# A two-layer decoder step: the opening of each layer reordered around the first normalisation

## The edit

The first block now loads, in this order: the identity, the gains of both layers, x (sample, then the prompt in two halves of the channels), the layer's first weight slab, and then the rest of the constants, the mask and the page tables. It also squares four of the eight tiles of x (ACT), adds them up (DVE), and multiplies six tiles of x by their gains into `ocT` (POOL). For the second layer the same squares, products and slab load stand in the last block of the first layer. In the layer, the first two `rgx` tiles are projected from `ocT`, that is from x without its roots; the column sums and the spreading of the roots stand behind the first tile and in the middle of the second; DVE multiplies these two tiles by the roots as it evacuates them, and then makes `hT`. The gate products run three tiles behind the projections where they ran two behind. The reciprocal in `scale` is gone, since 2 tanh / (1 + tanh) is replaced by (1 + a squared) tanh, with a square more on ACT. The loop over the layers is unrolled.

```diff
@@ first block
-            sp.dma_start(con[:, :], C["con"]).then_inc(sem("io_moved"), 16)
+            got = sem("x_in")
+            sp.dma_start(con[:, 0:P], C["con"][:, 0:P]).then_inc(got, 16)
+            sp.dma_start(gain_rows[0:L * KT, :], A["norm_mix_g"].rearrange("l (a n) -> (l a) n", n=P)).then_inc(got, 16)
+            sp.dma_start(xr[0:NB, NT, :], A["x_sample"][:, 0, :]).then_inc(got, 16)
+            for half in range(2):
+                cs = slice(half * 512, half * 512 + 512)
+                sp.dma_start(xr[:, 0:NT, cs], A["x_prompt"][0][:, cs].rearrange("(t p) n -> p t n", p=P)
+                             ).then_inc((got, sem("win_moved"))[half], 16)
+            load_first(sp, 0, sem("io_moved"))
+            sp.dma_start(con[:, P:], C["con"][:, P:]).then_inc(sem("io_moved"), 16)
...
-            sp.dma_start(xr[:, 0:NT, :], A["x_prompt"][0].rearrange("(t p) n -> p t n", p=P)).then_inc(sem("io_moved"), 16)
-            sp.dma_start(xr[0:NB, NT, :], A["x_sample"][:, 0, :]).then_inc(sem("io_moved"), 16)
+            sp.wait_ge(sem("io_moved"), 64)
...
+        @block.scalar
+        def _(act):
+            for k in range(EARLY_SQ):
+                act.wait_ge(sem("io_copied"), k + 2)
+                act.activation(hT[:, k, :], xT[:, k, :], ACT.Square).then_inc(sem("io_sq"), 1)
+
+        @block.gpsimd
+        def _(pool):
+            for k in range(EARLY_XG):
+                pool.wait_ge(sem("io_copied"), k + 2)
+                with_gain(pool, 0, k)
...
-    with nc.Fori(0, L) as l:
+    for l in range(L):
...
@@ first block of a layer, PE
-                norm_pe(pe, "mix", ms0)
...
-                spread_roots_pe(pe, "mix")
...
+                            if nm == "rgx" and n == 0:
+                                proj_T(pe, (nm, n), column, ocT, made=(lambda n_: since_start("io_sq", n_), 1 - EARLY_XG))
+                                norm_pe(pe, "mix", ms0)
+                            elif nm == "rgx" and n == 1:
+                                proj_T(pe, (nm, n), column, ocT, between=lambda: spread_roots_pe(pe, "mix"))
+                                turn_parameters()
+                            else:
+                                proj_T(pe, (nm, n), column, hT, made=(lambda n_: normed("mix", "h", n_), 1) if nm == "rgx" and n == 2 else None)
+                            if nm == "rgx" and n >= 3:
+                                gates(n - 3)
+                            if nm == "rgy" and n < 3:
+                                gates(5 + n)
@@ ACT
+                    own(act.activation(AC[:, n, :], TR[n % 2], ACT.Exp, scale=pk[:, 6, n:n + 1],
+                                       bias=pk[:, 6, n:n + 1]))
+                    act.activation(TR[n % 2], AC[:, n, :], ACT.Square).then_inc(sem("rg_a"), 1)
+
+                for n in range(2, KT):
                     evac_x(n)
-                    if n >= 2:
-                        gate_tanh(n - 2)
-                gate_tanh(6)
+                    if n >= 3:
+                        gate_tanh(n - 3)
+                gate_tanh(5)
@@ DVE
+                own(dve.tensor_copy(ROOTS, norm_roots(dve, own, "mix")))
+                def evac_rooted(n):
+                    wait_proj(dve, ("rgx", n))
+                    dve.tensor_tensor(two(XP[n][:, 3:3 + TA]), both(proj_pair(("rgx", n))), two(ROOTS), ALU.mult
+                                      ).then_inc(sem("proj_read_act"), 1)
+                evac_rooted(0)
+                for k in range(KT):
+                    dve.tensor_tensor(hT[:, k, :], ocT[:, k, :], ROOTS, ALU.mult).then_inc(sem("norm_h"), 1)
+                evac_rooted(1)
...
-                    own(dve.tensor_scalar(TX[n % 2], DN[n % 2], 1.0, None, ALU.add))
-                    own(dve.reciprocal(TX[n % 2], TX[n % 2]))
-                    dve.scalar_tensor_tensor(VB[:, n, :], DN[n % 2], 2.0, TX[n % 2], ALU.mult,
+                    dve.scalar_tensor_tensor(VB[:, n, :], TR[n % 2], 1.0, DN[n % 2], ALU.add,
                                              ALU.mult).then_inc(sem("rg_v"), 1)
@@ last block of a layer
             def _(sp):
                 loads_of_phase(sp, 5, l)
+                if l + 1 < L:
+                    slot_sem, landed = slab_ready(names[-NSLOT])
+                    sp.wait_ge(*slab_used(names[-NSLOT]))
+                    load_first(sp, l + 1, slot_sem)
+                    sp.wait_ge(slot_sem, landed + 16)
+
+            @block.gpsimd
+            def _(pool):
+                if l + 1 < L:
+                    wait_proj(pool, ("fd", 1, 8, 1))
+                    for k in range(EARLY_XG):
+                        if k in (0, 4):
+                            pool.wait_ge(*sums_done(NTH["fd", k // 4, 16, 1 - k // 4], "C21"))
+                        with_gain(pool, l + 1, k)
...
+                        if q == NTH["fd", 1, 0, 1] and l + 1 < L:
+                            act.wait_ge(*sums_done(NTH["fd", 0, 16, 1], "C21"))
+                            for k_ in range(EARLY_SQ):
+                                act.activation(hT[:, k_, :], xT[:, k_, :], ACT.Square).then_inc(sem("norm_sq"), 1)
```

More of the change, by code:

```diff
@@ L53 @@
 NPR = 88
+MIXG = NPR
 CC, _at = {}, 0
@@ L272, in build @@
     names = list(SLABS)
+    FIRST = names[0]
+    assert len(names) % NSLOT == 0
     TILES = tiles_of_layer()
@@ L288, in slab_ready @@
         i = names.index(name)
-        return sem(f"slab_in{i % NSLOT}"), 16 * sum(pieces(n) for n in names[i % NSLOT:i + 1:NSLOT])
+        return sem(f"slab_in{i % NSLOT}"), 16 * sum(pieces(n) for n in names[i % NSLOT:i + 1:NSLOT] if n != FIRST)
     def slab_used(name):
@@ L348, in loads_of_phase, with load_first @@
         for n in names[ahead[ph]:ahead[ph + 1]]:
-            load_slab(eng, n, l)
+            if n != FIRST:
+                load_slab(eng, n, l)
+    def load_first(eng, l, done):
+        t, r0, rt, c0, w = SLABS[FIRST]
+        src = A[t][l][r0 * P:(r0 + rt) * P, c0:c0 + w]
+        eng.dma_start(slab_view(FIRST), src.rearrange("(k p) n -> p k n", p=P)).then_inc(done, 16)
     def proj_pair(key):
@@ L367, in wait_proj, with proj_T @@
         eng.wait_ge(sem("proj_done"), TI[key] + 1)
-    def proj_T(pe, key, lhs, rhs, nk=KT, m=P, made=None):
+    def proj_T(pe, key, lhs, rhs, nk=KT, m=P, made=None, between=None):
         wait_proj_bank(pe, key)
@@ L374, in proj_T @@
             for k in range(nk):
-                if made and half == 0:
-                    pe.wait_ge(sem(made), k + 1)
+                if made and half == 0 and made[1] + k > 0:
+                    pe.wait_ge(*made[0](made[1] + k))
                 last = pe.matmul(pair[o][0:m, half, 0:HA], lhs(k), rhs[:, k, half * HA:(half + 1) * HA],
                                  start=(k == 0), stop=(k == nk - 1))
+            if between and half == 0:
+                between()
         last.then_inc(sem("proj_done"), 1)
@@ L615, in build, with with_gain @@
     page_rows = NB // 2
+    gain_rows = arena[:, 8 * DM:8 * DM + P]
+    EARLY_SQ, EARLY_XG = 4, 6
+    def with_gain(eng, l, k):
+        return eng.tensor_scalar(ocT[:, k, :], xT[:, k, :], par[:, MIXG + KT * l + k:MIXG + KT * l + k + 1], None, ALU.mult)
     with nc.Block() as block:
@@ L629, in _ @@
                          .to_broadcast([P, NB * NPG])).then_inc(sem("pages_in"), 16)
-            sp.dma_start(xr[:, 0:NT, :], A["x_prompt"][0].rearrange("(t p) n -> p t n", p=P)).then_inc(sem("io_moved"), 16)
-            sp.dma_start(xr[0:NB, NT, :], A["x_sample"][:, 0, :]).then_inc(sem("io_moved"), 16)
+            sp.wait_ge(sem("io_moved"), 64)
         @block.tensor
         def _(pe):
-            pe.wait_ge(sem("io_moved"), 80)
+            pe.wait_ge(sem("x_in"), 64)
+            pe.transpose(bank[7][:, 0:L * KT], gain_rows[0:L * KT, :], ident[0:L * KT, 0:L * KT]).then_inc(sem("io_turned"), 1)
             for k in range(KT):
-                if k >= 4:
-                    pe.wait_ge(sem("io_copied"), k - 3)
+                if k == 4:
+                    pe.wait_ge(sem("win_moved"), 16)
+                if k >= 3:
+                    pe.wait_ge(sem("io_copied"), k - 2)
                 for tt in range(NT):
@@ L642, in _ @@
                              ident[0:NB, 0:NB]).then_inc(sem("io_turned"), 1)
+        @block.scalar
[8 more added lines that the diff above has]
+                with_gain(pool, 0, k)
         @block.vector
         def _(dve):
+            own = Own(dve, sem("io_sum"), [0])
+            dve.wait_ge(sem("io_turned"), 1)
+            dve.tensor_copy(par[:, MIXG:MIXG + L * KT], bank[7][:, 0:L * KT]).then_inc(sem("io_copied"), 1)
             for k in range(KT):
-                dve.wait_ge(sem("io_turned"), k + 1)
+                dve.wait_ge(sem("io_turned"), k + 2)
                 dve.tensor_copy(xT[:, k, 0:T], bank[k % 4][:, :])
                 dve.tensor_copy(xT[:, k, T:TA], bank[4 + k % 4][:, 0:NB]).then_inc(sem("io_copied"), 1)
+            for k in range(1, EARLY_SQ):
+                dve.wait_ge(sem("io_sq"), k + 1)
```

(108 more changed lines are left out.)

## What the kernel has to compute

```python
def rms_norm(x, g):
    xf = x.astype(jnp.float32)
    y = xf * lax.rsqrt(jnp.mean(xf * xf, axis=-1, keepdims=True) + EPS)
    return (y * g.astype(jnp.float32)).astype(x.dtype)

def rglru(x, h0, w_a, b_a, w_x, b_x, lam):
    ...
    rec = jax.nn.sigmoid(jnp.einsum('btnc,ncd->btnd', xb, w_a.astype(f32)).reshape(B, T, C) + b_a.astype(f32))
    inp = jax.nn.sigmoid(jnp.einsum('btnc,ncd->btnd', xb, w_x.astype(f32)).reshape(B, T, C) + b_x.astype(f32))
    log_a = -RG_C * rec * jax.nn.softplus(-lam.astype(f32))
    a = jnp.exp(log_a)
    u = jnp.sqrt(-jnp.expm1(2.0 * log_a)) * (inp * xf)
    ...

def layer_forward(x, lw, nsa_fn, conv_buf, h0, s0):
    h = rms_norm(x, lw['norm_mix'])
    (rg_y, rg_x, ...) = split_cols(h @ lw['w_in'])
    xc, conv_new = causal_conv(rg_x, conv_buf, lw['rg_conv_w'], lw['rg_conv_b'])
    hr, h_last = rglru(xc, h0, ...)
    o_a = jax.nn.gelu(rg_y) * hr
    ...
    h = rms_norm(x, lw['norm_ffn'])
    x = x + (jax.nn.silu(h @ lw['w_ffn_gate']) * (h @ lw['w_ffn_up'])) @ lw['w_ffn_down']
```

## The kernel as it stood

| | |
|---|---|
| median of 3 runs | 3641.92 us (3641.07 to 3644.6) |
| profiled execution, own time | 3634.31 us |
| profiled execution, span | 3632.3 us |
| PE busy | 3393.8 us, 93% |
| PE weight load busy | 2624.6 us, 72% |
| DVE busy | 1904.2 us, 52% |
| ACT busy | 781.4 us, 22% |
| POOL (GpSimd) busy | 328.5 us, 9% |
| PE's idle time until the transposes of x (L640), first layer | 21.4 us |
| PE's idle time until the column sums (L666), first layer | 11.8 us |
| PE's idle time until the column sums (L666), second layer | 15.7 us |

### Profiler output for the unedited kernel

The page is one execution under the profiler, slowest core; times in us unless marked ns, Lnnn a source line. Parts: engine busy times, 40 slices in busy tenths (PEclk is TensorE's granted clock), DMA queues, the critical chain, the costliest instruction groups (busy, mean ns, idle before and its releaser), DMA issues. The chain is left out here.

```text
span 3632.3 us, 46782 instructions
## 1 busy us (share of the span) xinstructions
PE 3393.8 (93%) x17624; PEld 2624.6 (72%) x17624; DVE 1904.2 (52%) x4059; ACT 781.4 (22%) x1602; POOL 328.5 (9%) x440
## 2 busy tenths in 40 slices
PE   6999898989879998999989998999898899989999
PEld 5876756655558887888868676565555688878887
DVE  4714634557445555555566155245663455555555
ACT  2313322146300001000033233321562000010000
POOL 0000011024510000000000000200345000000000
PEclk8999998989989999999989999989899999999999
DMA  4121183220542331222132212812206422322131
GB/s 153 38 84 48 55 241 105 78 108 1 181 133 93 93 93 47 93 81 99 41 108 71 74 50 90 226 65 79 102 1 205 144 81 73 108 72 74 67 113 41
DMA packets 217821, 337.07 MB, mean 93 GB/s; under 512 B 56486, under 2 KB 116626, under 8 KB 212858
## 3 DMA queue, kind: packets, MB, share of 16 engines
q1 hardware_dynamic: 198010, 276.27, 23.6%
q0 software_dynamic: 10176, 48.77, 4.0%
q10 hardware_dynamic: 9408, 8.98, 0.8%
HBM read 313.63 MB, written 37.10 MB: 97 GB/s over the span
## 5 line engine op out<-in xcount | busy, mean ns | idle before, releaser
L377 PE MATMUL pair<-hT,ring 128*128 128x260 f32 (+1 forms) x2112 | 484.2, 391 | 7.8 <-ACT obT L1194 5.9
L377 PEld LDWEIGHTS pair<-hT,ring 128*128 128x128 f32 (+1 forms) x2112 | 408.3, 194 | 77.6 <-issue 8.3
L560 DVE TENSOR_TENSOR arena<-arena,pair 128x260 f32<-128x260 f32 x490 | 188.8, 422 | 397.8 <-PE pair L492 396.7
L492 PE MATMUL pair<-oaT,arena 128*128 128x260 f32 x1248 | 298.3, 382 | 0.0
L392 PE MATMUL pair<-ring,hT 128*128 128x512 f32 x640 | 278.7, 593 | 1.0 <-PEq L1444 1.0
L492 PE MATMUL pair<-hT,ring 128*128 128x260 f32 x1088 | 259.6, 393 | 6.7 <-DVE hT L718 3.8
L492 PEld LDWEIGHTS pair<-oaT,arena 128*128 128x128 f32 x1248 | 237.1, 190 | 36.4
L492 PE MATMUL pair<-hT,arena 128*128 128x260 f32 x1088 | 260.8, 383 | 1.2 <-DVE hT L521 1.2
L492 PEld LDWEIGHTS pair<-hT,ring 128*128 128x128 f32 x1088 | 212.5, 196 | 42.2 <-issue 5.2
L492 PEld LDWEIGHTS pair<-hT,arena 128*128 128x128 f32 x1088 | 206.6, 190 | 33.6 <-issue 2.0
L392 PEld LDWEIGHTS pair<-ring,hT 128*128 128x128 f32 x640 | 120.3, 190 | 146.2 <-issue 145.8
(11 more groups left out here) (421 smaller groups left out, 5017.5 us busy)
## 6 DMA issues: line engine op xcount, KB each, us to landing
ring<-in_w_in_dram SPq DMA_DIRECT2D x38, 2048.0 KB, 8.3
ring<-in_w_ffn_gate_dram SPq DMA_DIRECT2D x10, 2048.0 KB, 7.8
ring<-in_w_ffn_up_dram SPq DMA_DIRECT2D x10, 2048.0 KB, 7.8
ring<-in_w_ffn_down_dram SPq DMA_DIRECT2D x8, 2048.0 KB, 7.9
out_s_win_kv_dram<-in_cache_win_kv_dram SPq DMA_DIRECT2D x2, 8176.0 KB
ring<-in_state_gla_dram SPq DMA_DIRECT2D x8, 1024.0 KB
out_s_gla_dram<-ring SPq DMA_DIRECT2D x16, 512.0 KB, 3.0
ring<-in_w_in_dram SPq DMA_DIRECT2D x64, 128.0 KB, 3.3
```

The costliest lines, as they stand in the source:

```text
L377: last = pe.matmul(pair[o][0:m, half, 0:HA], lhs(k), rhs[:, k, half * HA:(half + 1) * HA], start=(k == 0), stop=(k == nk - 1))
L492: last = pe.matmul(step_bank(q, prod), a[:, k, :], b[:, k, :], start=(k == 0), stop=(k == kh - 1))
L560: dve.tensor_tensor(dst, a, step_bank(q, prod), op).then_inc(sem("st_sums"), 1)
```

## On the chip

New time over old: 0.9883, so faster.

The changed kernel takes 3598.95 us (median of 4 runs, 3597.07 to 3605.02) against 3642.09 us (4 runs, 3641.07 to 3644.6). The ratio is 0.9883, with a 95% interval of 0.9866 to 0.9901: 36 to 49 us faster. The profiled execution took 3598.72 us with a span of 3597.0 us, which is near its median. Before, the profiled execution (3634.31 us, span 3632.3) was the quickest of all runs of that kernel on record, the others lying between 3638.22 and 3650.99 us; so the two spans differ by 35.3 us only, where the medians differ by 43.1.

What follows compares the result with a forecast made beforehand. PE was taken to bound the kernel, with gains only from its idle time at the two openings: 20 + 18.5 - 3 = 35.5 us saved, so 3606 us, 8 times in 10 between 3597 and 3619.

Steps and rivals of the forecast that it cites:

- First layer: Opening of the first layer: first tile near 25 us, third near 44.5 instead of about 64.6; 20 us saved.
- Second layer: Opening of the second layer: first tile near 1826.4 us, third near 1844.5 instead of about 1863.1; 18.5 us saved.
- The normalisation under the first tiles: At the first layer's opening: column sums, roots and parameters between the first two tiles take 3 us at full clock.
- The reciprocals: DVE's reciprocals in the recurrent stage, where PE is busy 106.20 of 106.30 us: removing them should buy nothing.
- Given back to that chain: Evacuation, activations, scaling and convolution take about 10.2 us a tile beside PE's 9.1; PE waits some 1.5 us a layer.
- The sum of 35.5 us: Whole kernel: 20 us and 18.5 us saved at the two layers' openings, less 3 us given back.

## Looking back

### Why the prediction was right, and where it fell short

The change made the kernel 43 us faster (36 to 49) because TensorE no longer stands idle at the two openings of the layers: its waits there fell from 53.1 to 17.0 us in the profiled executions, while its work stayed the same. The forecast named these two openings as the whole gain, and the time came inside its range: 3606 us were forecast, 3598.95 measured. By size it fell 7 us short.

- *First layer, 20 us expected.* The forecast had the first tile at 25 us, when the first block's transfers would be done, and the third at 44.5 us. Measured: 24.34 and 43.47 us, where the third tile began at 64.6 us in the profiled execution of the kernel before, so 21.1 us earlier. That the block ends at 24 us is luck in part. The rates that the forecast names (2.1 MB of x at 240 GB/s, some 4 MB at 385) add up to 19 to 20 us, and nearly all was indeed in at 19.5 us. What held the block until 23.84 us was one transfer of 32 KB, the last of the page tables, issued at 16.37 us; VectorE waited 2.8 us for it. With x loaded last the first tile came at 33.68 us and the kernel took 3604.68 us.
- *Second layer, 18.5 us expected.* Measured: 17.9 us.
- *The normalisation under the first tiles.* Column sums, roots and parameters were taken to cost only their own 3 us between the tiles. They cost 3.4 us (1.07, 1.37, 0.24 and 0.69), with no wait. With only these put ahead of the first tile again the kernel took 3615.04 us, 16.1 us more, 8 in each layer.
- *The reciprocals, nothing expected.* Right for the kernel before: without them it took 3643.13 us against 3643.56, though VectorE had 30 us less to do in the first layer's recurrent stage. But they could not have stayed. The new order makes one chain of a tile's evacuation, activations, scaling and convolution; with the reciprocal put back into the changed kernel that chain took 12.83 us a tile, TensorE's own work 8.77, and the kernel 3628.5 us. The reciprocals' removal earns nothing and saves 29.6 us from being lost.
- *Given back to that chain, 1.5 us a layer expected.* Each layer shows one wait of 0.5 us. The chain was put at 10.2 us a tile; without the reciprocals it takes 9.59 us (evacuations at 81.02 and 90.61 us). TensorE's pace was put at 9.1 us, which adds up the 7.17 and 1.92 us of two rows that overlap; from one gate product to the next it is 8.77 us.
- *Where the missing 7 us are.* The sum of 35.5 us is nearly what the two profiled executions differ by, 35.6 us. But it was read off an execution of 3634.31 us and taken from a median of 3642 us. The kernel before without its reciprocals takes as long as the kernel before, and its trace is of a usual execution, 3641.72 us. In it the third tile begins at 68.0 us and not at 64.6, above all since all groups of x's transposes took 1.11 us, where the quick execution's fell to 0.66 from the third on; and the second layer takes 1759.6 us behind its third tile, not 1756.2. Against this trace the changed kernel saves 24.5 us in the first opening and 18.3 in the second, 42.8 together, and its span is 42.7 us shorter. So the mis-sized terms are the first layer's opening, 24.5 us for 20, and the 3 us given back, of which about 1 was seen. This rests on one trace of each kernel.
- *The loop.* The sum had no term of its own for it. Its end lies in the second layer's 18.5 us, which were read off the kernel's end, where no jump follows. With the loop alone unrolled the kernel before took 3631.84 us, 11.7 us less (8 to 17). Of these, 4.4 to 5.1 us were seen to go at the boundary, 1.28 of them a load of ScalarE's tables. The other 7 us were not located. They are as many as the forecast missed, but that they are the same isn't shown: behind the third tiles the unrolled kernel's layers took 1756.3 and 1756.4 us, and the changed kernel's, which is unrolled too, 1759.7 and 1760.1, no shorter than in the loop (1759.5 and 1759.6).

How the 43 us divide is shown only in part. About 16 us are the normalisation hidden under the first two tiles. The order of the loads is worth 3 to 9 us, and the loop's end 4.4 to 5.1 us at the boundary. The rest is put down to the squares, products and first slab being made ahead; these were not taken out one by one, and no run has the changed kernel with its loop put back. The parts need not add up, since each was measured against a different neighbour.

### What to carry to other kernels

A normalisation's scale per token commutes with the projection behind it: the first tiles can be multiplied without it and take it at their evacuation, and the whole chain of squares, sums and roots then runs under them. Before such a reordering, work out the period of the new chain that runs across the engines and compare it with the bottleneck's pace; an instruction that costs nothing in the old order can cost all of the gain in the new. The price of a loop's end can be more than its jump: here a load of tables of 1.28 us stood behind it. And before a saving that was read off a trace is taken from a median, look where the profiled execution lies among the runs; here it was 8 us under the median, and the forecast missed by 7.

### What the runs showed of the hardware

POOL's product of a tile of x with a gain for each partition took 1.62 us for 128x520, in the lines view of the changed kernel:

```profile
L632 POOL TENSOR_SCALAR ocT<-xT,par 128x520 f32<-128x520 f32 x8 | 12.9, 1623 | 14.5 <-DVE xT L693 9.2 <-POOLq L634 5.4
```

Another product of POOL by scalars of each partition, of 128x512, takes 0.77 us on average in the kernel before. The runs don't show why; TensorE's first tiles did not wait for it.

One and the same stretch of one kernel took 770.10 us in the first layer and 767.95 us in the second: the merge and the feed-forward part, in the looped kernel without reciprocals, with the same waits. The windows around its normalisation (stretch, its us, busy time of TensorE, its weight loads, VectorE, ScalarE and POOL, granted clock, DMA share, GB/s), first of the first layer, then of the second:

```profile
1408.80:1425.10 16.30, 10.28 (x37) 8.12 (x37) 11.10 (x19) 3.25 (x5) 0.00 (x0) 0.62 0.22 85
...
3208.80:3224.20 15.40, 9.26 (x36) 7.23 (x36) 11.05 (x19) 3.25 (x5) 0.00 (x0) 0.67 0.24 90
```

From its wait for the sums on, TensorE was granted a mean of 0.62 of its clock in the one and 0.67 in the other, that is a mixture of its two levels, 1.2 and 2.4 GHz, and was through 0.9 us sooner in the second. So two passes through equal code differed by 0.9 us at this one stretch with idle time and by 2.15 us in all, and a difference of that size between two kernels' traces needs the medians of many runs to be believed. The transposes at the kernel's start show it too: with equal code, eight groups of four took 1.11 us each in two traces, and in a third, the profiled execution of the kernel before, 0.66 us from the third group on.
